# Hybrid decoder layer on 8 cores: the attention of the halo one group of pairs ahead, and x1's high parts ahead of the gates' weights

## The chip, the cores and the metric

The kernel runs on 8 cores of one Trainium2 chip. The metric is the device time of the slowest core, in microseconds (us). The engines are named as in the profile: PE is TensorE (PEld its weight loads), DVE is VectorE, ACT is ScalarE, POOL is GpSimd, SP is SyncE, which issues all DMAs.

## The reference

One layer, with SEQ = 2048, D_MODEL = 1024, 16 query heads and 2 key heads of 64, a window of 128 and D_FF = 2816, everything in float32:

```python
qkv = x @ w_qkv + b_qkv
logits = scores - slopes * dist                      # window of 128 keys, else -inf
m = jnp.maximum(jnp.max(logits, -1), sink)
probs = exp(logits - m) / (sum(exp(logits - m)) + exp(sink - m))
mix = (probs @ v) @ w_o
x = layer_norm(ALPHA * x + mix, ln1_g, ln1_b)        # "x1"
ple = (p @ ple_w) * sigmoid(x @ ple_gate_w + ple_gate_b)
h = causal_depthwise_conv(x @ w_up, conv_w, conv_b)  # CONV_WIDTH = 3
ffn = (gelu(h[..., :D_FF]) * h[..., D_FF:]) @ w_down
x = layer_norm(ALPHA * x + ffn + ple, ln2_g, ln2_b)
```

## The kernel before

Each core computes 256 tokens (two blocks b of 128) for all features. The convolution looks two tokens back, so each core also computes x1 for the two tokens in front of its own: the halo. The halo is attended to apart from the tokens, with small tiles (16 rows are 2 tokens by 8 pairs).

Every large product is made three times in a reduced format: a number is split into a high part (names ending in h, written by ACT by a copy) and a low part (names ending in l, the difference, written by DVE or POOL), and PE multiplies high by high, high by low and low by high (`mm3`, L313 to L316). So each weight unit of 128x1024 passes through a DMA into `raw`, a copy on ACT (`high`, L706), a subtraction on DVE (`low`, L915) or POOL (`lows`, L1248, one 128x1024 unit after the other in the order of the table ORDER), and then PE. There are six slots of `raw` and six of high and low parts (w0h, w0l to w5h, w5l); a slot is loaded again when the low part in it is done. `low_on_vector` gives DVE the odd units of w_o ("o") and of the gate ("g"), and POOL the even ones.

No scheduler sets the order: each engine has its list of instructions written out by hand, and semaphores join the lists. The stages around the change:

Attention runs over 8 pairs j of query heads, two pairs (a group) at a time. On PE a group is `scores(j)`, `scores(j + 1)`, the projection of the queries of the next two pairs (`project_q`, half of the second one behind the transposes), `turn_prob` (probabilities transposed, L408), `turn_rden` (reciprocals of the denominators transposed, L443) and `weigh_v` (L429). DVE makes logits (L951), adds biases to the queries (`add_q`, L937), takes their low parts (`low_q`, L942), copies the turned probabilities of block 1 (`prob_out`, L975) and divides the outputs (`divide_o`, L982; `low_o`, L986). ACT takes the exponentials (L732), the queries' high parts (`q_high`), and copies the turned probabilities of block 0 (`prob_out`), the turned reciprocals (`rden_out`) and the outputs' high parts (`o_high`).

The halo's attention starts when all 8 query blocks are done. `halo_queries` on ACT gathers its queries (hqh, hql), `halo_scores` on PE (L453) multiplies them with the keys, DVE makes logits (L1029) and the exponents' biases (L1036, L1039), ACT the exponentials (`halo_exps`, L749, L751), PE turns them (`halo_turn_prob`, L462, L464), DVE copies them (L1044, L1045), PE weighs the values (`halo_weigh_v`, L472, L474), DVE divides (L1053) and PE turns the result (`halo_turn_o`, L480). In the kernel before this stands on PE behind the third group: halo scores, scores of pairs 6 and 7, four groups of embedding products (`embed`, L497, three products each), the turned probabilities of pair 6 and of block 0 of pair 7, the halo's turning and weighing, block 1 of pair 7.

After the output projection the layer norm gives zn, which PE turns block by block (`turn_x1`, L543). ACT scales a turned block to its high part (`high_x1`, L844), DVE scales it too and takes the low part (`add_x1`, L1125; `low_x1`, L1134), and PE multiplies it with the gate's weights of unit k (`gates(k)`, L564 and L570 for k = 0, else L314 to L316). Between the x1 blocks ACT copies the gate's weights three units ahead (`high("g", k + 3)`). Gate unit 3 lies in slot 5 (w5), 4 in w0, 5 in w1, 6 in w2. The halo's own mean and variance are products with ones (`halo_mean`, L548).

The last and longest stage is the feed-forward part, over 22 blocks of features.

## Time and profile before

| | |
|---|---|
| median of the runs shown | 322.23 us (321.83 to 322.63) |
| the profiled execution, its own time | 321.05 us |
| its span, on the slowest core (core 6) | 319.3 us |
| spans of the 8 cores | 318.6 to 319.3 us |
| granted clock of PE, mean of a core | 0.992 to 0.997 of full speed |
| busy: PE, DVE, ACT, POOL | 307.9, 206.2, 182.5, 178.8 us |

The span runs from the first to the last instruction of a core. The profile has start times and durations of instructions. Those of PE are pipelined and their ends modelled, so that two products that start 0.12 us apart each show 0.28 us; how long PE needed for a piece is read from one start to the next. An idle time in brackets is one that the model of ends leaves over; a shorter pause than a duration shows as none.

### The profile page before, as it was taken

The numbers are of one execution on the slowest core, as the hardware profiler recorded it, in microseconds if no ns is written. First come the engines' busy times: TensorE is split into PE (matmuls) and PEld (weight loads), VectorE is DVE, ScalarE is ACT, GpSimd is POOL, SyncE is SP. The second block draws the span as 40 slices with busy tenths as digits, with TensorE's granted clock in tenths as the row PEclk, the third lists the DMA queues.
The fourth block names the chain that finished last, engine by engine and source line by source line (L and its number), as shares of the span: only waits on it lengthen the run. The fifth ranks groups of instructions, "written<-read, shape, count | busy, mean of one in ns | idle before, by whom it ended". The sixth has DMA issues, their size and how long they took to land.

```text
span 319.3 us, 5876 instructions; the slowest of 8 cores (318.6 to 319.3 us)
## 1 busy us (share of the span) xinstructions
PE 307.9 (96%) x2225; PEld 283.7 (89%) x2225; DVE 206.2 (65%) x392; ACT 182.5 (57%) x329; POOL 178.8 (56%) x98
## 2 busy tenths in 40 slices
PE   7999999999998999999999999999999999999991
PEld 7989999879996788999999999999999999999980
DVE  1777767869976656355577666666666766663465
ACT  4659878787315719785555555555555555555400
POOL 1024752509920626999997566666555556598510
PEclk9999999999999999999999999999999999999998
DMA  7999814407393097656645666655554556454003
GB/s 195 282 330 284 265 55 125 130 6 200 83 293 150 12 309 232 182 189 199 197 135 197 199 199 199 197 199 197 189 185 145 178 196 221 132 172 170 0 2 131
DMA packets 16332, 55.57 MB, mean 174 GB/s; under 512 B 1952, under 2 KB 2096, under 8 KB 16304
## 3 DMA queue, kind: packets, MB, share of 16 engines
q1 hardware_dynamic: 16304, 55.19, 54.9%
q8 instruction: 18, 0.29, 0.4%
q14 instruction: 10, 0.08, 0.1%
HBM read 54.13 MB, written 1.05 MB: 173 GB/s over the span
## 4 chain that ended last, share of the span: by engine, by line
PE 86%; DMA 4%; SPq 3%; DVE 2%; ACT 1%; POOL 1%; issue 1%; DVEq 1%
PE bank L314 26%; PE bank L316 26%; PE bank L315 25%; DMA raw<-w_q 4%; PE bank L429 2%; PE bank L408 2%; SPq L283 1%; PE bank L388 1%; POOL w5l L1257 1%; PE bank L526 1%; PE bank L564 1%; PE bank L543 1%; PE bank L443 1%; DVE prob L951 0%; DVEq L913 0%
## 5 line engine op out<-in xcount | busy, mean ns | idle before, releaser
L885 ACT ACTIVATE tap<-bank,cols 128x256 f32<-128x256 f32 x44 | 24.8, 564 | 60.6 <-PE bank L316 60.6
L1190 DVE SCALAR_TENSOR_TENSOR tap<-bank,cols,tap 128x256 f32<-128x256 f32 x44 | 21.3, 484 | 54.2 <-ACT tap L885 54.2
L1257 POOL TENSOR_TENSOR w5l<-raw,w5h 128x1024 fp32r<-128x1024 f32 x14 | 34.2, 2442 | 25.1 <-ACT w5h L704 25.1
L1257 POOL TENSOR_TENSOR w2l<-raw,w2h 128x1024 fp32r<-128x1024 f32 x14 | 34.6, 2472 | 22.4 <-ACT w2h L704 22.4
L1257 POOL TENSOR_TENSOR w0l<-raw,w0h 128x1024 fp32r<-128x1024 f32 x13 | 31.3, 2408 | 13.2 <-ACT w0h L704 13.2
L1257 POOL TENSOR_TENSOR w3l<-raw,w3h 128x1024 fp32r<-128x1024 f32 x13 | 33.2, 2555 | 5.9 <-ACT w3h L704 5.8
L316 PE MATMUL bank<-x1h,w5l 128*128 128x258 f32 x88 | 24.9, 283 | 0.0
L315 PE MATMUL bank<-x1l,w5h 128*128 128x258 f32 x88 | 24.9, 283 | 0.0
L314 PE MATMUL bank<-x1h,w5h 128*128 128x258 f32 x88 | 24.8, 282 | 0.0
L1192 DVE SCALAR_TENSOR_TENSOR bank<-bank,cols,tap 128x256 f32<-128x256 f32 x44 | 21.7, 493 | 3.3
L919 DVE TENSOR_TENSOR w1l<-raw,w1h 128x1024 fp32r<-128x1024 f32 x10 | 23.5, 2349 | 0.0
L919 DVE TENSOR_TENSOR w4l<-raw,w4h 128x1024 fp32r<-128x1024 f32 x10 | 23.3, 2332 | 0.0
L316 PE MATMUL bank<-x1h,w0l 128*128 128x258 f32 x80 | 22.7, 284 | 0.0
L314 PE MATMUL bank<-x1h,w3h 128*128 128x258 f32 x80 | 22.7, 283 | 0.0
L316 PE MATMUL bank<-x1h,w2l 128*128 128x258 f32 x80 | 22.6, 283 | 0.0
L314 PE MATMUL bank<-x1h,w0h 128*128 128x258 f32 x80 | 22.6, 282 | 0.0
L314 PE MATMUL bank<-x1h,w2h 128*128 128x258 f32 x80 | 22.6, 282 | 0.0
L315 PE MATMUL bank<-x1l,w0h 128*128 128x258 f32 x80 | 22.6, 282 | 0.0
L315 PE MATMUL bank<-x1l,w3h 128*128 128x258 f32 x80 | 22.6, 282 | 0.0
L315 PE MATMUL bank<-x1l,w2h 128*128 128x258 f32 x80 | 22.5, 281 | 0.0
L316 PE MATMUL bank<-x1h,w3l 128*128 128x258 f32 x80 | 22.4, 280 | 0.0
L704 ACT ACTIVATE w4h<-raw 128x1024 fp32r<-128x1024 f32 x15 | 15.9, 1059 | 5.7 <-DMA raw<-w_gate 3.2
(351 smaller groups left out, 1060.7 us busy)
## 6 DMA issues: line engine op xcount, KB each, us to landing
raw<-w_up SPq DMA_DIRECT2D x44, 512.0 KB, 6.4
raw<-w_down SPq DMA_DIRECT2D x22, 512.0 KB, 4.9
raw<-w_o SPq DMA_DIRECT2D x8, 512.0 KB, 3.9
raw<-w_gate SPq DMA_DIRECT2D x8, 512.0 KB, 6.2
front<-first_in SPq DMA_DIRECT2D x8, 385.0 KB, 8.8
raw<-w_q SPq DMA_DIRECT2D x6, 512.0 KB, 13.5
raw<-w_ple SPq DMA_DIRECT2D x2, 512.0 KB, 5.1
g_b<-ln_g SPq DMA_DIRECT2D x2, 512.0 KB, 7.6
```

What stands on the lines that cost most here:

```text
L283: sp.dma_start(front[:, k, :], first_in[k, :, 0:FIRST_W + NK]).then_inc(first_in_ok[k], 16)
L314: pe.matmul(o, a[0], b[0], start=start, stop=False, skip_group_check=True)
L315: pe.matmul(o, a[0], b[1], start=False, stop=False, skip_group_check=True)
L316: return pe.matmul(o, a[1], b[0], start=False, stop=stop, skip_group_check=True)
L408: last = pe.transpose(bank[B_S[j % 2][b]][:, (2 * kt + h) * P:(2 * kt + h + 1) * P], prob[j % 2][:, b * KV + h, kt * P:(kt + 1) * P], iden ...
L429: last = pe.matmul(bank[B_PV[j % 2]][h * HD:(h + 1) * HD, first:end], v[:, t, h * HD:(h + 1) * HD], probT[j % 2][:, slots, h * P:(h + 1) * ...
L704: return sc.activation(o, i, ACT.Copy)
L885: sc.activation(tap[a][:, :], up_bank(kind, f)[:, HALO:NQ], ACT.Identity, scale=cols[:, c + 2:c + 3], bias=cols[:, c + 3:c + 4]).then_inc( ...
L919: ve.tensor_tensor(w[1][:, :], raw[u % RAW][:, :], f32(w[0][:, :]), ALU.subtract).then_inc(w_lo_ve, 1)
L1190: ve.scalar_tensor_tensor(tap[a][:, :], src[:, 1:1 + TOK], cols[:, c + 1:c + 2], tap[a][:, :], ALU.mult, ALU.add)
L1192: return ve.scalar_tensor_tensor(src[:, 0:TOK], src[:, 0:TOK], cols[:, c:c + 1], tap[a][:, :], ALU.mult, ALU.add)
L1257: gp.tensor_tensor(w[1][:, :], raw[u % RAW][:, :], f32(w[0][:, :]), ALU.subtract).then_inc(w_lo_gp, 1)
```

## The change

On PE, the first of eight steps of query block 2 goes in front of the scores of pair 1. In the group of pairs 4 and 5, query block 7 runs in one piece ahead of the transposes of probabilities; the halo's scores stand behind these and ahead of `turn_rden`. The reciprocals of group 2 are turned into another bank, the one of the probabilities of pair 4, and so wait for ACT's copy of these. The halo's turning goes between the scores of pairs 6 and 7, its weighing behind the last group of embedding products, with the transposes of pair 7 whole behind it.

On ACT, in the group of pairs 4 and 5, the weights of "o" 0, the query block 7 and both copies of the halo's queries go in front of the two copies of probabilities, and the halo's exponentials in front of the copies of outputs. The copy of the weights "p" 0 goes one group ahead. On DVE, the bias and low part of query block 7 go in front of the copies of probabilities, the halo's logits between these copies and its biases behind them; the low parts of outputs 4 and 5 go between the logits of pair 6 and behind them; the halo's turned probabilities are copied ahead of those of pair 6. POOL takes the low part of "p" 0 in its second group instead of the third.

In the gates, ACT takes x1's high part k + 1 ahead of the gate's weights k + 3, and the last part of the layer norm's scaling after two more instructions.

Line numbers of the changed kernel are higher by 2 to 20 (the halo's logits: L1018 instead of L1029; x1's high part: L848 instead of L844).

```diff
         def rden_bank(group):
-            return bank[B_Q[1] if group < PAIRS // 2 - 1 else B_S[0][0]]
+            return bank[B_Q[1] if group < PAIRS // 2 - 2 else B_S[0][0]]
...
             def scores(j):
+                if j == PAIRS - 2:
+                    pe.wait_ge(rdenT_ok, PAIRS // 2 - 1)
...
             def turn_rden(group):
                 pe.wait_ge(rden_spread, group + 1)
-                if group < PAIRS // 2 - 1:
+                if group < PAIRS // 2 - 2:
                     pe.wait_ge(q_lo, 2 * group + 3)
                 else:
-                    for b in range(TB):
-                        pe.wait_ge(probT_ok[b], PAIRS - 1)
+                    pe.wait_ge(probT_ok[0], 2 * group + 1)
...
             def halo_scores():
                 pe.wait_ge(hq_ok, 2)
-                pe.wait_ge(rdenT_ok, PAIRS // 2 - 1)
...
                 if j == 0:
                     turn_v()
+                    project_q(2, 0, 1)
                 scores(j + 1)
-                project_q(j + 2, 0, KT)
+                project_q(j + 2, int(j == 0), KT)
                 project_q(j + 3, 0, KT // 2)
+                if j == PAIRS - 4:
+                    project_q(j + 3, KT // 2, KT)
                 turn_prob(j)
                 turn_prob(j + 1)
-                project_q(j + 3, KT // 2, KT)
+                if j == PAIRS - 4:
+                    halo_scores()
+                else:
+                    project_q(j + 3, KT // 2, KT)
                 turn_rden(j // 2)
                 for i in (j, j + 1):
                     weigh_v(i)
 
-            halo_scores()
             scores(PAIRS - 2)
+            halo_turn_prob()
             scores(PAIRS - 1)
             for k in range(2):
                 embed(0, 0, k)
-            for k in range(2):
-                embed(0, 1, k)
+            embed(0, 1, 0)
             turn_prob(PAIRS - 2)
-            turn_prob_block(PAIRS - 1, 0)
-            halo_turn_prob()
+            embed(0, 1, 1)
             halo_weigh_v()
-            turn_prob_block(PAIRS - 1, 1)
+            turn_prob(PAIRS - 1)
             halo_turn_o()
...
# ScalarE, for j in range(0, PAIRS - 2, 2)
                 q_high(j + 2)
+                if j == PAIRS - 4:
+                    high("o", 0)
+                    q_high(j + 3)
+                    halo_queries(0)
+                    halo_queries(1)
                 prob_out(j)
                 prob_out(j + 1)
                 if j + 4 < PAIRS:
                     high("q", j + 4)
                     high("q", j + 5)
-                else:
-                    high("p", 0)
-                    high("o", 0)
-                q_high(j + 3)
+                    q_high(j + 3)
...
-                if j == PAIRS - 4:
-                    halo_queries(0)
                 rden_out(j // 2)
+                if j == PAIRS - 6:
+                    high("p", 0)
                 if j == PAIRS - 4:
-                    halo_queries(1)
+                    halo_exps()
                 for i in (j, j + 1):
                     o_high(i)
             exps(PAIRS - 2)
-            exps(PAIRS - 1, 0, 1)
-            halo_exps()
-            exps(PAIRS - 1, 1, TB)
+            exps(PAIRS - 1)
...
# ScalarE, for k in range(KT), behind high_x1(k)
-                if k == 1:
+                if 1 <= k and k + 2 < KT:
+                    high("g", k + 2)
+                if k == 2:
                     normalise_z(3)
-                if k + 3 < KT:
-                    high("g", k + 3)
...
# VectorE, for j in range(0, PAIRS - 2, 2)
                 inverse(j // 2)
-                prob_out(j)
-                prob_out(j + 1)
-                add_q(j + 3)
-                low_q(j + 3)
+                if j == PAIRS - 4:
+                    add_q(j + 3)
+                    low_q(j + 3)
+                    prob_out(j)
+                    halo_logits()
+                    prob_out(j + 1)
+                    halo_sink()
+                else:
+                    prob_out(j)
+                    prob_out(j + 1)
+                    add_q(j + 3)
+                    low_q(j + 3)
                 for i in (j, j + 1):
                     divide_o(i)
-                low_o(j)
+                if j < PAIRS - 4:
+                    low_o(j)
+            logits(PAIRS - 2, 0, 1)
+            low_o(PAIRS - 4)
+            logits(PAIRS - 2, 1, TB)
             low_o(PAIRS - 3)
...
             sum_sink(PAIRS // 2 - 1)
-            prob_out(PAIRS - 2)
             ve.wait_ge(h_turned, 1)
...
+            prob_out(PAIRS - 2)
             ve.wait_ge(h_exp, 1)
...
# GpSimd
+            lows_of = (("q", 4), ("q", 6), ("o", 0), ("o", 1))
             for group in range(PAIRS // 2 - 1):
                 spread_rden(group)
-                lows(UNIT["q", 4] + 2 * group, UNIT["q", 4] + 2 * group + 2)
+                lows(UNIT[lows_of[group]], UNIT[lows_of[group + 1]])
```

`halo_logits()` and `halo_sink()` hold the instructions on the halo's logits and biases that the kernel before had written out, unchanged.

On PE, behind the query blocks of the third group, stood these rows before. L443 turns the reciprocals (rden_b), L429 weighs the values (v), L453 is the halo's scores (hqh, hql) and L388 the first scores of pair 6:

```order
L316 MATMUL bank<-xh,w3l 128x258
L443 MATMUL bank<-ident,rden_b 128x128 x4
L429 MATMUL bank<-probT_94,v 64x256 x2
L429 MATMUL bank<-probT_94,v 64x128 x4
L429 MATMUL bank<-front,v 64x256 x2
L429 MATMUL bank<-front,v 64x128 x4
L453 MATMUL bank<-kh,hqh 128x130 x2
L453 MATMUL bank<-kl,hqh 128x130 x2
L453 MATMUL bank<-kh,hql 128x130 x2
L388 MATMUL bank<-kh,qh 128x256 x2
```

The same place now, with the transposes of the probabilities of pairs 4 and 5 (L410) right behind the last query block:

```order
L316 MATMUL bank<-xh,w3l 128x258
L410 MATMUL bank<-ident,prob_93 128x128 x8
L410 MATMUL bank<-ident,front 128x128 x8
L453 MATMUL bank<-kh,hqh 128x130 x2
L453 MATMUL bank<-kl,hqh 128x130 x2
L453 MATMUL bank<-kh,hql 128x130 x2
L444 MATMUL bank<-ident,rden_b 128x128 x4
L431 MATMUL bank<-probT_94,v 64x256 x2
L431 MATMUL bank<-probT_94,v 64x128 x4
L431 MATMUL bank<-front,v 64x256 x2
L431 MATMUL bank<-front,v 64x128 x4
L390 MATMUL bank<-kh,qh 128x256 x2
```

The halo's scores have moved from behind the weighing to between the transposes and the reciprocals; between them and query block 7 stand 16 transposes now, and were 4 transposes and 12 products (in 4 rows) for each of two pairs.

Further on, PE's place of the halo's turning (L462, L464) and weighing (L472, L474) before. L497 is the last product of the embedding, L408 the transposes of pairs 6 (prob) and 7 (front):

```order
L497 MATMUL bank<-w4h,pl 128x512
L408 MATMUL bank<-ident,prob_93 128x128 x8
L408 MATMUL bank<-ident,front 128x128 x4
L462 MATMUL bank<-ident,hprob 128x16 x2
L464 MATMUL bank<-ident,hprob 2x16 x2
L472 MATMUL bank<-v,hprobT 16x64
L474 MATMUL bank<-v_first,hprobT_first 16x64
L472 MATMUL bank<-v,hprobT 16x64
L474 MATMUL bank<-v_first,hprobT_first 16x64
L408 MATMUL bank<-ident,front 128x128 x4
L480 MATMUL bank<-ident,ho 128x16
```

And now:

```order
L410 MATMUL bank<-ident,prob_93 128x128 x8
L497 MATMUL bank<-w4h,ph 128x512
L497 MATMUL bank<-w4l,ph 128x512
L497 MATMUL bank<-w4h,pl 128x512
L472 MATMUL bank<-v,hprobT 16x64
L474 MATMUL bank<-v_first,hprobT_first 16x64
L472 MATMUL bank<-v,hprobT 16x64
L474 MATMUL bank<-v_first,hprobT_first 16x64
L410 MATMUL bank<-ident,front 128x128 x8
L480 MATMUL bank<-ident,ho 128x16
```

The halo's turning is gone from here (it stands between the two pairs of scores), and three embedding products stand in front of its weighing.

On ACT, the first blocks of x1 before (x1h is its high part, w5h to w1h the gate's weights 3 to 5, zn the layer norm's scaling):

```order
L844 ACTIVATE x1h<-bank,cols 128x256 [waits x1_turned]
L852 ACTIVATE zn<-bank,shift,rstd 128x384
L704 ACTIVATE ple<-bank 128x512 [waits w_used]
L704 ACTIVATE w5h<-raw_54 128x1024 [waits w_used,raw_in5]
L844 ACTIVATE x1h<-bank,cols 128x256 [waits x1_turned]
L852 ACTIVATE zn<-bank,shift,rstd 128x128 [waits zn_ve]
L704 ACTIVATE w0h<-raw_49 128x1024 [waits w_used,raw_in0]
L844 ACTIVATE x1h<-bank,cols 128x256 [waits x1_turned]
L704 ACTIVATE w1h<-raw_50 128x1024 [waits w_used,raw_in1]
```

And now:

```order
L848 ACTIVATE x1h<-bank,cols 128x256 [waits x1_turned]
L856 ACTIVATE zn<-bank,shift,rstd 128x384
L708 ACTIVATE ple<-bank 128x512 [waits w_used]
L848 ACTIVATE x1h<-bank,cols 128x256 [waits x1_turned]
L708 ACTIVATE w5h<-raw_54 128x1024 [waits w_used,raw_in5]
L848 ACTIVATE x1h<-bank,cols 128x256 [waits x1_turned]
L708 ACTIVATE w0h<-raw_49 128x1024 [waits w_used,raw_in0]
L856 ACTIVATE zn<-bank,shift,rstd 128x128 [waits zn_ve]
L848 ACTIVATE x1h<-bank,cols 128x256 [waits x1_turned]
```

Each block of x1 has passed the weights that stood in front of it; the third has passed two copies' worth, since the second passed w5h and it passed w0h and the scaling.

## Rows read from the trace of the kernel before

**Rows 1.** The page's part 1: busy us (share) xinstructions, by engine.

```profile
PE 307.9 (96%) x2225; PEld 283.7 (89%) x2225; DVE 206.2 (65%) x392; ACT 182.5 (57%) x329; POOL 178.8 (56%) x98
```

**Rows 2.** Timeline of PE, 23 to 28 us: start, us, instructions [idle <-releaser].

```profile
23.59 0.38 PE L388 MATMUL bank<-kh,qh 64*128 64x256 f32 x2 [0.17 <-DVE ql L942]
...
27.97 0.36 PE L314 MATMUL bank<-xh,w5h 128*128 128x258 f32 x1 [0.34 <-POOL w5l L1257]
```

**Rows 3.** Timeline of PE, 52 to 68 us.

```profile
52.84 1.03 PE L408 MATMUL bank<-ident,prob 128*128 128x128 f32 x8
...
54.51 0.36 PE L314 MATMUL bank<-xh,w3h 128*128 128x258 f32 x1
...
56.03 0.60 PE L443 MATMUL bank<-ident,rden_b 128*128 128x128 f32 x4
...
58.45 0.33 PE L453 MATMUL bank<-kh,hqh 64*128 64x130 f32 x2
...
58.84 0.33 PE L388 MATMUL bank<-kh,qh 64*128 64x256 f32 x2
...
65.07 0.29 PE L462 MATMUL bank<-ident,hprob 16*128 16x16 f32 x2 [0.16 <-ACT hesink L751]
...
65.79 0.28 PE L472 MATMUL bank<-v,hprobT 128*16 128x64 f32 x2 [0.37 <-DVE hprobT_first L1045]
...
67.39 0.66 PE L443 MATMUL bank<-ident,rden_b 128*128 128x128 f32 x4
```

**Rows 4.** Timeline of PE, 103 to 117 us.

```profile
103.49 0.29 PE L548 MATMUL bank<-front,ones 128*128 128x16 f32 x2
...
103.73 0.47 PE L314 MATMUL bank<-w3h,x1h 128*128 128x512 f32 x1
...
106.59 0.38 PE L543 MATMUL bank<-ident,zn 128*128 128x128 f32 x2
...
107.03 0.47 PE L314 MATMUL bank<-w4h,x1h 128*128 128x512 f32 x1
...
110.11 0.29 PE L548 MATMUL bank<-hsq,ones 128*128 128x16 f32 x2
...
110.25 0.48 PE L314 MATMUL bank<-w5h,x1h 128*128 128x512 f32 x1
...
116.15 0.38 PE L543 MATMUL bank<-ident,zn 128*128 128x128 f32 x2
...
116.28 0.48 PE L314 MATMUL bank<-w1h,x1h 128*128 128x512 f32 x1
```

**Rows 5.** Timeline of POOL, 25 us.

```profile
25.42 2.40 POOL L1257 TENSOR_TENSOR w5l<-raw,w5h 128x1024 fp32r<-128x1024 f32 x1 [0.98 <-ACT w5h L704]
```

**Rows 6.** Timeline of DVE, 54 to 58 us.

```profile
54.79 0.69 DVE L975 COPY front<-bank 128x512 f32<-128x512 f32 x1 [0.18 <-PE bank L408]
...
56.23 0.55 DVE L937 TENSOR_SCALAR bank<-bank,table,bqs 128x258 f32<-128x258 f32 x1 [0.76 <-PE bank L316]
...
57.24 0.43 DVE L942 TENSOR_TENSOR ql<-bank,qh 128x258 fp32r<-128x258 f32 x1 [0.45 <-ACT qh L704]
```

**Rows 7.** Timeline of ACT, 57.9 us.

```profile
57.90 0.22 ACT L704 ACTIVATE hql<-ql 128x16 fp32r<-128x16 f32 x1
```

**Rows 8.** Groups of ACT, 63 to 66 us: busy us, mean ns | idle before.

```profile
L749 ACT ACTIVATE hprob<-hprob,hbias,hal 16x130 f32<-16x130 f32 x2 | 1.0, 479 | 0.0
```

**Rows 9.** Timeline of ACT, 104 and 110 us.

```profile
104.30 1.05 ACT L704 ACTIVATE w0h<-raw 128x1024 fp32r<-128x1024 f32 x1
...
110.31 0.57 ACT L844 ACTIVATE x1h<-bank,cols 128x256 fp32r<-128x256 f32 x1 [1.79 <-PE bank L543]
```

**Rows 10.** Timeline of DVE, 106 to 113 us.

```profile
106.80 2.10 DVE L919 TENSOR_TENSOR w5l<-raw,w5h 128x1024 fp32r<-128x1024 f32 x1
...
111.88 1.22 DVE L919 TENSOR_TENSOR w1l<-raw,w1h 128x1024 fp32r<-128x1024 f32 x1
```

**Rows 11.** Timeline of POOL, 105 us.

```profile
105.42 2.40 POOL L1257 TENSOR_TENSOR w0l<-raw,w0h 128x1024 fp32r<-128x1024 f32 x1 [7.21 <-ACT w0h L704]
```

More of the change, by code:

```diff
@@ L811, in _ @@
                     copy(ps_[0][:, :, :], p_raw[:, :, :]).then_inc(p_hi, 1)
+                rden_out(j // 2)
+                if j == PAIRS - 6:
+                    high("p", 0)
                 if j == PAIRS - 4:
-                    halo_queries(0)
-                rden_out(j // 2)
-                if j == PAIRS - 4:
-                    halo_queries(1)
+                    halo_exps()
                 for i in (j, j + 1):
@@ L942, in low_q, with logits @@
                 ve.tensor_tensor(ql[:, j, :], q_bank(j)[:, 0:NQ], f32(qh[:, j, :]), ALU.subtract).then_inc(q_lo, 1)
-            def logits(j):
+            def logits(j, first=0, end=TB):
                 ve.wait_ge(qk_ps, j + 1)
@@ L948, in logits @@
                     ve.wait_ge(prob_turned, TB * (j - 1))
-                for b in range(TB):
+                for b in range(first, end):
                     for h in range(KV):
@@ L1010, in _, with halo_logits, halo_sink @@
             low_q(1)
+            def halo_logits():
+                ve.wait_ge(h_qk, 1)
+                for h in range(KV):
+                    last = ve.tensor_tensor_reduce(hprob[0:HR, h, :], bank[B_HS[h]][0:HR, 0:HK],
+                                                   hal[0:HR, H_DIST:H_DIST + HK], 1.0, hsink[0:HR, h:h + 1],
+                                                   ALU.add, ALU.max, hm[0:HR, h:h + 1])
+                last.then_inc(h_read, 1)
+            def halo_sink():
+                own()
+                ve.scalar_tensor_tensor(hbias[0:HR, :], hm[0:HR, :], -1.0, hal[0:HR, H_SLOPE:H_SLOPE + KV],
+                                        ALU.mult, ALU.mult)
+                own()
+                ve.tensor_tensor(hsmx[0:HR, :], hal[0:HR, H_SINK:H_SINK + KV], hbias[0:HR, :], ALU.add).then_inc(h_max, 1)
             for j in range(0, PAIRS - 2, 2):
```

12 lines of the change are left out of this document (removed).

## The prediction

> **What bounds the kernel now.** I read the page's busy shares first. TensorE (PE) is busy for 307.9 of 319.3 us, 96% [rows 1], so an edit can only gain what PE stands still, or stands still unseen between instructions that the page counts as busy. The list of PE's waits comes next: the longer ones are at the start of the kernel and ahead of the first block of x1, where no edit reaches. That leaves the timeline of PE at the edited places, where I read start times, since modelled ends overlap. Four idle times are shown: 0.17 us ahead of the second pair's scores and 0.34 us ahead of query block 3 [rows 2], then 0.16 us ahead of the halo's turned probabilities and 0.37 us ahead of its weighing [rows 3]. Two more are unseen, in the gates. After two transposes of zn the gates' first product normally starts 0.13 us later (116.15 to 116.28), but 0.44 us later at 106.59 to 107.03. After the halo's mean product it normally starts 0.14 us later (110.11 to 110.25), but 0.24 us later at 103.49 to 103.73 [rows 4]. So the unseen stalls are 0.31 + 0.10 = 0.41 us. All that the edited stages stand still is 0.17 + 0.34 + 0.53 + 0.41 = 1.45 us, 0.45% of the span; from there to the end PE is the bound and hands on what it is given.
>
> **Part 1, first three products of query block 2 ahead of the second pair's scores.** They fill the 0.17 us. But the next wait, 0.34 us, ends when GpSimd (POOL) has the low parts of block 3 at 25.42 + 2.40 = 27.82 [rows 2, 5], and POOL was itself waiting for ScalarE's (ACT's) copy. Nothing there moves, so query block 3 starts at 27.97 as before and the wait grows to 0.5 us: gain 0. A core whose weights come earlier could gain up to 0.17, so the bounds are 0 and 0.17; the time is that of the slowest core, and I take 0.
>
> **Part 2, the halo's scores one group ahead.** Costs first; the last query block now runs in one piece.
>
> - The sixteen transposes of probabilities, behind half of query block 7 before, now stand behind all of it and start half a block later than 52.84. Half a block is 56.03 - 54.51 = 1.52 us of which about 0.08 is the change-over back from transposes (an estimate); so they start at 54.28, and they last 54.51 - 52.84 = 1.67 us [rows 3]. PE is at the halo's scores at 55.95.
> - These need the low parts of the halo's queries. The chain before was VectorE (DVE) bias at 56.23, 0.20 us after PE's next instruction at 56.03, low parts at 57.24 for 0.43 us, then ACT's copy of 0.22 us [rows 3, 6, 7]. That copy stood in a queue (57.90) and now stands in none: 0.20 + 1.01 + 0.43 + 0.22 with 0.04 to 0.08 for each of two hand-overs is 1.96 us. From 54.28 this gives 56.24: a new stall of 0.29 us.
> - The scores take 58.84 - 58.45 = 0.39 us, to 56.63. The turning of the reciprocals now needs a bank that ACT's copy of probabilities frees, and that copy is queued behind the halo's. DVE's copy of the same shape is 0.69 us [rows 6]; I take 0.6 to 0.7 for ACT's, from 56.1: new stall 0.1 us.
> - DVE has the halo's logits in front of the second copy. They start at 56.85, take about 0.55, and the copy 0.69: 58.1, and PE wants it at 56.75 + 0.5 + 0.9 = 58.15. A tie: 0 to 0.05.
> - What goes: the change-over inside the query block, 0.08 us.
>
> So the scores of pair 6 start 0.29 + 0.10 + 0.02 - 0.08 = 0.33 us late, at 59.17 instead of 58.84. Queued behind the two new PE waits are the weighing of pairs 4 and 5 and then those scores; who waits for them is DVE's logits, which now come without the halo's pieces in front and between (two of about 0.5 us), so DVE ends its sixth and seventh pair at 64.2 as before.
>
> Gains: from the scores of pair 6 to the last turning of reciprocals PE took 67.39 - 58.84 = 8.55 us [rows 3]. The two waits, 0.16 + 0.37 = 0.53 us, go. Their covers now: DVE's biases behind its copy (58.1, and about 0.5 us) and ACT's exponentials, 1.0 us for the two [rows 8], let the halo's probabilities be ready near 59.6 to 59.7, and PE comes for them behind pair 6's scores, at 59.9. DVE copies the turned ones behind its logits, near 64.7, and PE, with pair 7's scores and four groups of embedding products in front, comes at about 65.0. That is some 0.3 us of room each, estimates both; if it is missing, the lack comes straight back. The probabilities of pair 7 are turned in one piece, which saves change-overs like the one above: I put 0.15 us on two of them, an estimate. Sum 0.68 us. Net of part 2: 0.33 - 0.68 = -0.35 us.
>
> Bounds of the new waits: nothing (if the chain has shorter hand-overs than read, and what goes is then all gain, -0.76), or each of them at its whole length: 0.29 + 0.60 + 0.69 = 1.58 us, net +0.8. The rows are nearest to 0.41.
>
> ACT's copy for the first embedding weights moves one group ahead and stands in front of two copies of outputs, of which it holds up the first by less than 0.5 us; DVE takes that one only after its own second division, so I cost it at nothing. POOL's low parts and the loads that SyncE issues behind them come earlier; no load moves past another.
>
> **Part 3, x1's high parts in front of the gates' weights.** The third high part was queued behind two weight copies (1.05 us each [rows 9]) and started long after its block was turned. In front of them it is ready before the gates want it, and so is the second: the whole 0.41 us goes. The weight copies move behind by 0.5 to 3 us; the earliest that PE asks for any is one whole gate block, over 3 us, later, so that costs nothing by itself. The last block's scaling is far from wanted.
>
> There is one catch. DVE's low parts of a gate weight took 2.10 us at 106.80 against 1.22 us at 111.88 [rows 10]; the long one ran beside POOL's of 105.42 to 107.82 and ended 1.08 us after it [rows 11]: it stood until POOL was done. The Trainium skill, "SBUF — State Buffer", section "SBUF: two separate sides", says that a VectorE operation with two SBUF inputs and a GpSimd operation take a common pair of ports as an exclusive lock, for the whole instruction. By that rule whoever starts first wins, and the change makes the starts a near tie twice; this trace agrees with the rule. From the rows: DVE begins a low part 111.88 - 110.31 = 1.57 us after ACT's high part starts. POOL begins 105.42 - 104.30 = 1.12 us after ACT's weight copy starts [rows 9 to 11], which now comes right behind the high part, 0.47 to 0.57 us after its start: 1.59 to 1.69. DVE is 0.02 to 0.12 us ahead, at about 105.3 and again at about 111.5. I take DVE first both times and the full 0.41. Bounds: 0.41 and 0.
>
> **Sum.** 0 - 0.35 - 0.41 = -0.76 us. The profiled execution took 321.05 us (span 319.3), so it would take 320.3. The median of the runs shown, 322.23, lies 1.18 above the profiled one; from it the forecast is 321.5 us, 0.24% less. A measurement of this kernel can tell some 2% from no change, so this is "within 2%".
>
> **Rivals.**
> - *POOL takes the ports first.* For it: 0.02 us is less than such starts vary. Then the first DVE low part ends at 105.3 + 2.4 + 1.1 = 108.8, as before (108.90), and gate block 3, wanted at 109.84, starts about 0.13 late. The second ends at 111.5 + 2.4 + 1.1 = 115.0, the next x1 block is split by 116.1, and gate block 5 is wanted at 116.28 - 0.41 = 115.87: some 0.27 late. 0.40 of the 0.41 are lost: 321.9 us. The Trainium skill's rule just named is what would do this. Against it: DVE is ahead in the rows.
> - *The halo's waits come in series (slower).* PE's query block, DVE, ACT, PE's halo scores, DVE's logits and copy, PE's weighing, all one behind another, in front of the scores of pair 6. It decides once the new waits pass 0.41 + 0.76 = 1.17 us; at their whole length, 1.58, the kernel is 0.4 us slower: 322.6 us. For it: a wait for ACT and one for DVE are added where PE shows none. Against: most of ACT's and DVE's copies run beside each other.
> - *No effect.* The covers of the two removed waits are missing (DVE's sixteen logits end when they did), so 0.53 us come back in front of the halo's weighing, and the gates keep most: 322.23 + 0.33 - 0.15 - 0.41, near 322.0, or 322.4 if the unseen stalls in the gates are change-over and no wait. Against: the 0.3 us of room, and the 0.13 and 0.14 us in [rows 4] where ACT had been in time.
>
> **How the numbers follow.** The forecast gets 0.55, POOL first 0.17, no effect 0.15, series 0.13. The times run from 321.5 to 322.6; the low bounds of parts 2 and 3 (-0.76, -0.41) and 0.17 for part 1 give 320.9. The runs shown differ by 0.8 us among themselves, which I add by half on either side: 320.5 to 323.0. All cases lie within 2%; 0.01 each remains for something that I have not seen.
>
> **What would show it.** Right: no idle time of PE at the halo's turning and weighing; a small new one, near 0.3, ahead of the halo's scores, and 0.1 ahead of the turning of reciprocals of group 2; scores of pair 6 at 59.2 and the output projection 0.35 us earlier than before; 0.13 us from zn's transposes to gate block 2; DVE's low part of gate 3 at 1.2 us with POOL's longer; the wait for block 3's low parts grown to 0.5. Wrong: low parts of 2 us or more in both places; more than 0.8 us of idle PE between 55 and 59 us; idle PE near 65 us; query block 3 starting earlier on the slowest core.

## The result and the profile after

The changed kernel takes 320.66 us (median of 37 runs) where the kernel before took 321.92 us in 36 runs beside it: a ratio of 0.9962, 95% interval 0.9951 to 0.9974, that is 1.2 us less (0.8 to 1.6). This is "within 2%", as forecast, and a little faster. Executions of every kernel in which cores of a die show a clock of 0.81 to 0.96 and which take 4% or more longer are left out of the ratios and of the counts below.

The page of after, busy shares; its slowest core is core 5, with a span of 318.5 us against 319.3:

```profile
PE 307.4 (97%) x2225; PEld 283.2 (89%) x2225; DVE 204.0 (64%) x392; ACT 182.8 (57%) x329; POOL 180.8 (57%) x98
```

PE's list of waits on the same core (in total, times, longest):

```profile
PE bank L506 <- POOL ones L1257: 1.0, 1, 1.0
PE bank L335 <- ACT wf L708: 0.9, 1, 0.9
PE bank L564 <- ACT x1h L848: 0.7, 1, 0.7
PE bank L543 <- ACT zn L856: 0.5, 1, 0.5
PE bank L314 <- DVE w3l L936: 0.3, 1, 0.3
```

The four waits of [rows 2, 3] are gone from it: those of the scores, of query block 3, of the halo's turning (L462) and of its weighing (L472). What took the place of the last two is not in the list either. It has to be read from start times, in PE's timeline where the halo's scores (L453) and the turning of the reciprocals (L444) now stand:

```profile
53.62 1.04 PE L410 MATMUL bank<-ident,prob 128*128 128x128 f32 x8
54.49 1.04 PE L410 MATMUL bank<-ident,front 128*128 128x128 f32 x8
55.57 0.33 PE L453 MATMUL bank<-kh,hqh 64*128 64x130 f32 x2
...
56.13 0.63 PE L444 MATMUL bank<-ident,rden_b 128*128 128x128 f32 x4
56.69 1.09 PE L431 MATMUL bank<-probT,v 128*64 128x256 f32 x12
57.61 1.04 PE L431 MATMUL bank<-front,v 128*64 128x256 f32 x12
58.58 0.38 PE L390 MATMUL bank<-kh,qh 64*128 64x256 f32 x2
...
59.50 0.29 PE L462 MATMUL bank<-ident,hprob 16*128 16x16 f32 x2
...
59.77 0.39 PE L390 MATMUL bank<-kh,qh 64*128 64x256 f32 x2
...
64.57 0.29 PE L472 MATMUL bank<-v,hprobT 128*16 128x64 f32 x2
...
66.61 0.66 PE L444 MATMUL bank<-ident,rden_b 128*128 128x128 f32 x4
```

No row shows idle time, yet two stalls are there. Before, PE went from the first of the sixteen transposes to the next product in 54.51 - 52.84 = 1.67 us [rows 3]; here it takes 55.57 - 53.62 = 1.95: a stall of 0.28 us. The halo's scores took 0.39 us before [rows 3]; here the reciprocals come 56.13 - 55.57 = 0.56 us behind them, 0.17 us more. Of these some 0.08 us are a wait for ACT, and 0.09 us are there without any wait, as query_copy_behind shows below. What PE waited for is in ACT's and DVE's timelines:

```profile
55.29 0.23 ACT L708 ACTIVATE hql<-ql 128x16 fp32r<-128x16 f32 x1 [0.17 <-DVE ql L946]
55.41 0.58 ACT L708 ACTIVATE probT<-bank 128x512 f32<-128x512 f32 x1
...
58.78 0.18 ACT L753 ACTIVATION_READ_ACCUMULATOR hprob<-hprob,hbias,hal 16x1 f32 x1
58.87 0.19 ACT L755 ACTIVATE hesink<-hsmx 16x2 f32<-16x2 f32 x1
```
```profile
54.83 0.43 DVE L946 TENSOR_TENSOR ql<-bank,qh 128x258 fp32r<-128x258 f32 x1 [0.45 <-ACT qh L708]
...
56.72 0.67 DVE L979 COPY front<-bank 128x512 f32<-128x512 f32 x1
...
63.77 0.18 DVE L1062 COPY hprobT<-bank 128x32 f32<-128x32 f32 x1
63.87 0.17 DVE L1063 COPY hprobT_first<-bank 2x32 f32<-2x32 f32 x1
```

ACT's copy of the low parts ends at 55.52 and the halo's scores start 0.05 us behind it; its copy of the probabilities ends at 55.99 and the reciprocals start 0.14 us behind it. DVE's copy ends at 57.39, 0.22 us before the weighing asks for it at 57.61. On the other side, the halo's exponentials are done at 59.06, 0.44 us before PE turns them, and the turned copies at 64.04, 0.53 us before PE weighs with them. The room is larger than the 0.3 us forecast.

In the gates, PE, then DVE and POOL:

```profile
102.70 0.29 PE L548 MATMUL bank<-front,ones 128*128 128x16 f32 x2
102.85 0.48 PE L314 MATMUL bank<-w3h,x1h 128*128 128x512 f32 x1
...
105.70 0.38 PE L543 MATMUL bank<-ident,zn 128*128 128x128 f32 x2
105.84 0.47 PE L314 MATMUL bank<-w4h,x1h 128*128 128x512 f32 x1
```
```profile
104.47 1.22 DVE L923 TENSOR_TENSOR w5l<-raw,w5h 128x1024 fp32r<-128x1024 f32 x1
...
110.70 1.22 DVE L923 TENSOR_TENSOR w1l<-raw,w1h 128x1024 fp32r<-128x1024 f32 x1
```
```profile
104.50 3.46 POOL L1276 TENSOR_TENSOR w0l<-raw,w0h 128x1024 fp32r<-128x1024 f32 x1 [7.04 <-ACT w0h L708]
...
110.72 3.45 POOL L1276 TENSOR_TENSOR w2l<-raw,w2h 128x1024 fp32r<-128x1024 f32 x1 [2.24 <-ACT w2h L708]
```

Of [rows 4], the 0.24 us is 0.15 us now and the 0.44 us is 0.14. DVE was first in both ties, by 0.03 and 0.02 us (and by 0.02 to 0.03 us on each of the 64 profiled cores of the kernels that have this order on ACT and DVE), and POOL's 2.40 us [rows 11] became 3.46 and 3.45: it stood for about 1.05 us of DVE's 1.22.

**Where the time went, by stretches.** Start times on PE cut each core's span into six stretches. The marks are the first products of query block 3, of the scores of pair 6, of the last turning of reciprocals (L444), of gate block 0 and of the feed-forward. Each number is the median over the eight cores of one profiled execution, in us.

| kernel | start to query block 3 | to scores of pair 6 | to last reciprocals | to gate block 0 | to feed-forward | to the end | span |
|---|---|---|---|---|---|---|---|
| before | 27.48 | 30.80 | 8.55 | 32.80 | 24.80 | 194.52 | 318.90 |
| after | 27.26 | 31.21 | 8.02 | 32.80 | 24.37 | 194.38 | 318.10 |
| after_again | 27.94 | 31.22 | 8.02 | 32.79 | 24.38 | 194.65 | 319.00 |
| part1_alone | 27.62 | 30.81 | 8.55 | 32.80 | 24.79 | 194.27 | 319.00 |
| part2_alone | 28.05 | 31.26 | 8.02 | 32.79 | 24.79 | 194.34 | 319.25 |
| part3_alone | 27.74 | 30.80 | 8.55 | 32.80 | 24.38 | 194.28 | 318.70 |
| part1_undone | 27.69 | 31.21 | 8.03 | 32.77 | 24.38 | 194.23 | 318.35 |
| gpsimd_first | 27.73 | 31.21 | 8.02 | 32.78 | 24.67 | 194.62 | 319.25 |
| halo_copy_late | 27.88 | 31.63 | 8.02 | 32.78 | 24.37 | 194.37 | 319.15 |
| reciprocals_first | 27.98 | 31.35 | 8.03 | 32.78 | 24.37 | 194.41 | 318.95 |
| turned_copy_behind | 27.70 | 31.21 | 8.35 | 32.77 | 24.37 | 194.36 | 319.00 |
| query_copy_behind | 27.85 | 31.40 | 8.03 | 32.80 | 24.37 | 194.32 | 318.85 |

The four inner stretches mostly repeat within 0.05 us between cores and kernels, so they can weigh an edit of 0.1 us. The first and the last can't: they differ by over 0.5 us between executions and cores. The experiments below are read in this table first, and by their ratios second.

The medians hide two things. From query block 3 to query block 4, where no edit changes the order of PE, PE takes 8.69 or 8.70 us on 66 of the 96 cores and 8.75 to 8.78 on the other 30, in eleven of the twelve kernels; this alone moves a median of the second column by up to 0.07 us. And one core, core 2 of part1_alone, took 34.30 us to gate block 0, where no other took over 33.11. Both are taken up below.

**Part 2 in pieces.** Counted from query block 6, which lies behind that place, the way to the scores of pair 6 repeats to 0.01 us on the eight cores of every kernel. The pieces are from start to start on PE, medians of the eight cores in us, and the other kernels repeat them to 0.02 us where their edits don't reach:

| piece | before | after | difference |
|---|---|---|---|
| query block 6 | 3.00 | 3.00 | 0 |
| query block 7 | 1.45 + 1.53 | 2.89 | -0.08 |
| sixteen transposes of pairs 4 and 5 | 1.66 | 1.95 | +0.29 |
| halo's scores | 0.39 | 0.56 | +0.18 |
| turning of the reciprocals | 0.53 | 0.56 | +0.03 |
| weighing of pairs 4 and 5 | 1.89 | 1.89 | 0 |
| **query block 6 to the scores of pair 6** | 10.44 | 10.85 | +0.41 |
| scores of pairs 6 and 7 | 1.58 | 0.92 + 0.91 | +0.25 |
| halo's turning, before with the wait of 0.37 behind it | 0.72 | 0.27 | -0.44 |
| embedding products and transposes of pair 6 | 3.89 | 3.88 | -0.01 |
| transposes of pair 7, before with the wait of 0.16 | 0.77 + 0.59 | 1.02 | -0.33 |
| halo's weighing and last turning | 1.02 | 1.02 | 0 |
| **scores of pair 6 to the last reciprocals** | 8.55 | 8.02 | -0.53 |

So the transposes of pair 7 in one piece save 0.33 - 0.16 = 0.17 us beside their wait. The halo's turning, which now stands between the scores of pairs 6 and 7, costs these 0.25 us and is itself 0.07 us shorter beside its wait.

### The profile page after: what moved, and what is told of

Its sections match the earlier page's. It is cut to its first block, busy times and chain, and to the rows that moved or that the text cites. A ratio compares the mean times of both kernels' runs of the same rounds, so it can differ in the third digit from the quotient of the medians.

```text
span 318.5 us, 5876 instructions; the slowest of 8 cores (317.6 to 318.5 us)
## 1 busy us (share of the span) xinstructions
PE 307.4 (97%) x2225; PEld 283.2 (89%) x2225; DVE 204.0 (64%) x392; ACT 182.8 (57%) x329; POOL 180.8 (57%) x98
## 2 busy tenths in 40 slices
DMA packets 16332, 55.57 MB, mean 174 GB/s; under 512 B 1952, under 2 KB 2096, under 8 KB 16304
## 3 DMA queue, kind: packets, MB, share of 16 engines
HBM read 54.13 MB, written 1.05 MB: 173 GB/s over the span
## 4 chain that ended last, share of the span: by engine, by line
PE 90%; DMA 4%; DVE 1%; SPq 1%; DVEq 1%; ACT 1%; issue 0%; POOL 0%
PE bank L314 27%; PE bank L316 26%; PE bank L315 26%; DMA raw<-w_q 4%; PE bank L431 2%; PE bank L410 2%; PE bank L390 2%; SPq L283 1%; PE bank L497 1%; PE bank L526 1%; PE bank L564 1%; PE bank L444 1%; PE bank L543 1%; DVEq L917 0%; DVE stats L1086 0%
## 5 line engine op out<-in xcount | busy, mean ns | idle before, releaser
L1276 POOL TENSOR_TENSOR w2l<-raw,w2h 128x1024 fp32r<-128x1024 f32 x14 | 35.7, 2551 | 24.7 <-ACT w2h L708 24.7
L1276 POOL TENSOR_TENSOR w0l<-raw,w0h 128x1024 fp32r<-128x1024 f32 x13 | 32.4, 2489 | 13.7 <-ACT w0h L708 13.7
L708 ACT ACTIVATE w3h<-raw 128x1024 fp32r<-128x1024 f32 (+1 forms) x17 | 17.1, 1007 | 3.8 <-PE bank L316 2.1
```

Of the source, the lines that this page charges most:

```text
L708: return sc.activation(o, i, ACT.Copy)
L1276: gp.tensor_tensor(w[1][:, :], raw[u % RAW][:, :], f32(w[0][:, :]), ALU.subtract).then_inc(w_lo_gp, 1)
```

## The experiments

**The parts, each alone, and all together again.** part1_alone is the kernel before with

```diff
+                    project_q(2, 0, 1)
                 scores(j + 1)
-                project_q(j + 2, 0, KT)
+                project_q(j + 2, int(j == 0), KT)
```

part3_alone is the kernel before with

```diff
-                if k == 1:
+                if 1 <= k and k + 2 < KT:
+                    high("g", k + 2)
+                if k == 2:
                     normalise_z(3)
-                if k + 3 < KT:
-                    high("g", k + 3)
```

part2_alone is the changed kernel with both of these taken back; after_again is the changed kernel itself.

> Only the first three products of query block 2 go ahead of the second pair's scores; all else as before. Theory A (the gain shows wherever the low parts of block 3 are not late): from the first scores to query block 3 PE takes 5.4 us on most cores instead of 5.5 to 5.7, and the later stretches stay as before (30.80, 8.55, 32.80, 24.80 us): 0.1 to 0.25 us less, a ratio of 0.9995. Rival, as forecast: the wait for block 3's low parts grows by what is filled and query block 3 starts no earlier: 0.

> Only the halo's attention goes one group ahead, with its copies. Theory A, by the trace of the changed kernel: from query block 3 to the scores of pair 6 31.21 us instead of 30.80 (+0.41), from there to the last turning of reciprocals 8.02 instead of 8.55 (-0.53), the gates as before (24.80): 0.12 us less, a ratio of 0.9996. Rival: the forecast's size, -0.35 us, which would need the second stretch at 7.87.

> Only ACT's order in the gates is changed. Theory A: from gate block 0 to the feed-forward part 24.37 us instead of 24.80, all other stretches as before: 0.43 us less, a ratio of 0.9987; DVE's low part of gate 3 takes 1.2 us and POOL's beside it 3.4. Rival (the pauses are change-over between shapes and no wait): 24.80 stays.

> The changed kernel as it is, on this chip and beside its parts. Theory A: the three parts add up in the stretches: -0.2, +0.41, -0.53, 0.00 and -0.43 us, some 0.8 us less, a ratio of 0.9976. Rival: the whole is worth more than its parts (the ratio measured so far, 0.9962, is 1.2 us less), so that a stretch behind the gates is shorter as well.

Measured: part1_alone 322.44 us, ratio 1.0016 (0.9988 to 1.0044); part2_alone 321.79 us, 0.9991 (0.9980 to 1.0001); part3_alone 322.18 us, 0.9995 (0.9980 to 1.0011); after_again 321.53 us, 0.9976 (0.9958 to 0.9993). None of the three parts alone can be told from no change by its time; the stretches tell them apart. Part 2 costs 0.41 us in front of the scores of pair 6 (10.85 us from query block 6; the 0.46 of the table is five cores with the longer way to query block 4), and gives back 0.53 behind them. Part 3 gives 0.42 in the gates and changes no other inner stretch. In the changed kernel the three terms stand side by side: +0.41, -0.53, -0.43, together -0.55 us. The rival's shorter stretch behind the gates isn't there (194.65 us against 194.52). Part 1 changes no inner stretch. It shows once, as a cost: on core 4 of part1_alone the weights of query block 2 came late, and PE stood on them ahead of the scores of pair 1. These take 0.91 us, which before would have passed inside that wait:

```profile
24.83 0.36 PE L314 MATMUL bank<-xh,w4h 128*128 128x258 f32 x1 [1.87 <-POOL w4l L1255]
```

**A fall of the clock that part 2 takes away.** Core 2 of part1_alone has the 34.30 us. From 68.13 to 71.54 us PE was granted half of its clock there, 1.2 GHz instead of 2.4. The rows give the stretch, its length, PE's busy time, the granted clock and the share and GB/s of the DMAs; behind them PE's timeline:

```profile
64.50:68.13 3.63, 3.10 (x27) 1.00 0.00 0
68.13:71.54 3.41, 3.41 (x25) 0.50 0.03 7
```
```profile
67.90 1.80 PE L429 MATMUL bank<-probT,v 128*64 128x256 f32 x12
69.48 1.93 PE L429 MATMUL bank<-front,v 128*64 128x256 f32 x12
71.34 0.47 PE L314 MATMUL bank<-oh,w5h 128*128 128x258 f32 x1
```

The weighing of pairs 6 and 7 took 71.34 - 67.90 = 3.44 us, and 1.89 us on core 3 (67.43 to 69.32): 1.5 us lost. Right before the clock fell PE had run the halo's turning and weighing, with the two waits of [rows 3], 0.17 and 0.37 us here. No other profiled core has such a fall inside the kernel. But it lowers the mean clock of a core to 0.989 (half of 3.41 us is 0.5% of 320.7), and the mean clocks of all executions show a gap: a core has 0.990 or less, or 0.992 or more.

| kernel | executions | with a core at 0.990 or less |
|---|---|---|
| before, beside the experiments | 66 | 37 |
| part1_alone | 11 | 8 |
| part3_alone | 11 | 7 |
| the nine runs with part 2 (after, after_again, part2_alone and all below) | 101 | 0 |

In before such a core took 319.9 to 322.7 us, median 320.5, the others 319.2, and it was the slowest one in 33 of the 37 executions. The median of those 37 is 322.45 us, of the other 29 321.71, of all 66 322.14. So part 2 takes some 0.4 us off the median of before that no stretch of the table shows, while part1_alone and part3_alone keep the fall and its cost. Over the cores without it the median span is 319.2 us in before, 319.2 in part2_alone, 319.05 in part1_alone, 318.6 in part3_alone and 318.65 in after_again, near what the stretches say (0.12, 0.1, 0.43 and 0.65 us less). That all these cores fell at the same place is not shown, as only one was profiled; nor is what in part 2 takes the fall away, the waits that are gone or the small products of the halo that no longer stand together.

**Part 1 undone** in the changed kernel (the first diff the other way).

> The changed kernel with the first three products of query block 2 behind the second pair's scores again. Theory A: from the first scores to query block 3 5.5 to 5.7 us instead of 5.4, all else as in the changed kernel: some 0.2 us more than it. Rival, as forecast: the same time as the changed kernel.

Measured: 321.16 us, ratio 0.9961 (0.9944 to 0.9979). It isn't told from the changed kernel, whose interval covers it. Over the profiled cores of the kernels up to reciprocals_first in the table, from the first pair's scores to query block 3 the median is 5.54 us with part 1 (48 cores) and 5.66 without (32). Of these, the low parts of block 3 held PE back (it started within 0.2 us of their end) in 15 of 48 and in 10 of 32; where they didn't, it is 5.43 and 5.54. So part 1 saves about 0.1 us there on most cores, which the spread of 0.5 us in the whole start hides.

**GpSimd first.** DVE drains three times (`own()` is a drain) ahead of two of its low parts, so that POOL takes the ports first:

```diff
+                if k in (0, 2):
+                    for _ in range(3):
+                        own()
                 if k in (0, 2, 4):
                     low("g", k + 3)
```

> The changed kernel with DVE held back by three drains (some 0.2 us) ahead of the low parts of gate 3 and gate 5, so that POOL's low part starts first. Theory A (one of the two stands for the other's whole instruction): both of DVE's low parts last over 3 us instead of 1.22, POOL's 2.4 instead of 3.46; from gate block 0 to the feed-forward part 24.37 becomes 24.6 to 24.8 us. Rival (they only slow each other, or it doesn't matter who starts): low parts of at most 2 us and 24.37 to 24.4.

Measured: 321.40 us, ratio 0.9974 (0.9957 to 0.9991). The gates' stretch is 24.67 us instead of 24.37, 0.30 longer; the rival was priced at 0.40. POOL's, then DVE's timeline, core 0:

```profile
104.87 2.40 POOL L1279 TENSOR_TENSOR w0l<-raw,w0h 128x1024 fp32r<-128x1024 f32 x1 [7.03 <-ACT w0h L708]
...
111.11 2.40 POOL L1279 TENSOR_TENSOR w2l<-raw,w2h 128x1024 fp32r<-128x1024 f32 x1 [2.02 <-ACT w2h L708]
```
```profile
105.11 3.23 DVE L923 TENSOR_TENSOR w5l<-raw,w5h 128x1024 fp32r<-128x1024 f32 x1 [0.18 <-issue]
...
111.35 3.24 DVE L923 TENSOR_TENSOR w1l<-raw,w1h 128x1024 fp32r<-128x1024 f32 x1 [0.18 <-issue]
...
117.41 1.22 DVE L923 TENSOR_TENSOR w3l<-raw,w3h 128x1024 fp32r<-128x1024 f32 x1
```

POOL starts 0.24 us ahead and keeps its 2.40 us; DVE's 1.22 us becomes 3.23, ending 1.07 us behind POOL's end. The same two instructions with the starts the other way round gave 1.22 and 3.46. Each time the first keeps its time, and the second grows by what is left of the first, less 0.13 to 0.15 us: by 2.01 where 2.16 us were left, by 1.06 where 1.19 were left, and before by 0.88 where 1.02 were left [rows 10, 11]. That is the exclusive lock of the Trainium skill, "SBUF — State Buffer", section "SBUF: two separate sides", and all three cases agree with it. PE pays ahead of two of its blocks: from zn's transposes to gate block 5 it is 0.36 us instead of 0.13 on this core, and from the halo's mean to gate block 3 0.22 instead of 0.14 (median of the cores).

```profile
115.42 0.38 PE L543 MATMUL bank<-ident,zn 128*128 128x128 f32 x2
115.78 0.47 PE L314 MATMUL bank<-w1h,x1h 128*128 128x512 f32 x1
```

**The halo's copy late.** ACT copies a buffer onto itself between the halo's high parts and its low parts, which puts these 0.4 us later:

```diff
                     halo_queries(0)
+                    sc.wait_ge(q_lo, PAIRS)
+                    copy(v_tmp[:, :], v_tmp[:, :])
                     halo_queries(1)
```

> The changed kernel with an added copy of 128x386 (some 0.4 to 0.5 us) on ACT between the query's low part and the halo's copy of it. Theory A (PE's new wait is the end of this chain, and nothing behind it has room): the halo's scores start 0.4 to 0.5 us later against query block 3, and the scores of pair 6 as much; from query block 3 to there 31.6 to 31.7 us instead of 31.21, and nothing comes back in the next stretch (8.02). Rival (ACT's copies of the probabilities set the pace, the halo's has room): 31.21 to 31.3.

Measured: 321.48 us, ratio 0.9981 (0.9961 to 1.0002). The halo's scores start 28.61 us after query block 3 instead of 28.20, the scores of pair 6 at 31.63 instead of 31.21, and the next stretch is 8.02 as before. All of it comes through and none comes back, so the chain from the last query block over DVE and ACT to the halo's scores is what PE waits for there. In pieces, the way from query block 6 to the scores of pair 6 is 11.26 us instead of 10.85, all of it ahead of the halo's scores.

**The reciprocals first.** If the halo's scores wait for ACT, something else could go in front of them. PE turns the reciprocals ahead of them, ACT's first copy of probabilities goes ahead of the halo's low parts, and DVE's logits behind both copies:

```diff
-                if j == PAIRS - 4:
-                    halo_scores()
-                else:
+                if j < PAIRS - 4:
                     project_q(j + 3, KT // 2, KT)
                 turn_rden(j // 2)
+                if j == PAIRS - 4:
+                    halo_scores()
...
                     halo_queries(0)
-                    halo_queries(1)
                 prob_out(j)
+                if j == PAIRS - 4:
+                    halo_queries(1)
...
                     prob_out(j)
+                    prob_out(j + 1)
                     halo_logits()
-                    prob_out(j + 1)
```

> The changed kernel with the turning of the reciprocals ahead of the halo's scores on PE, ACT's copy of the probabilities of pair 4 between the two copies of the halo's queries, and the halo's logits on DVE behind both copies of probabilities. Theory A: one of the two new waits (0.28 and 0.17 us) covers the other; PE waits once, 0.28 us, ahead of the turning: from query block 3 to the scores of pair 6 31.05 to 31.1 us instead of 31.21, the next stretch 8.02. Rival (the halo's exponentials now come late for their turning): the 0.15 us come back there, 8.15 or more.

Measured: 321.09 us, ratio 0.9966 (0.9951 to 0.9981), and 31.35 us in its stretch instead of 31.21. From query block 6 it is 10.93 us instead of 10.85 on all cores, so 0.08 us are the edit's and the rest is the longer way to query block 4, which five cores have here. Either way it is longer, and the theory fell. PE's and ACT's timelines, core 3:

```profile
55.15 1.04 PE L410 MATMUL bank<-ident,front 128*128 128x128 f32 x8
56.38 0.63 PE L444 MATMUL bank<-ident,rden_b 128*128 128x128 f32 x4 [0.20 <-ACT probT L708]
56.94 0.33 PE L453 MATMUL bank<-kh,hqh 64*128 64x130 f32 x2
```
```profile
55.66 0.58 ACT L708 ACTIVATE probT<-bank 128x512 f32<-128x512 f32 x1
56.14 0.22 ACT L708 ACTIVATE hql<-ql 128x16 fp32r<-128x16 f32 x1
```

The bank of the reciprocals is the one that ACT's copy frees. PE comes for it at 55.15 + 0.87 = 56.02, the copy ends at 56.24, and PE starts at 56.38: one stall of 0.36 us. The new wait is longer than either of the two that it was to cover, since ACT's list still has the query's and the halo's high parts in front of that copy. In pieces, the transposes take 0.16 us more than in the changed kernel (1.24 for the last eight instead of 1.08), the halo's scores 0.08 less (0.48 instead of 0.56), and the rest is the same: +0.08.

**ACT's second copy behind the probabilities.** Of that, ACT's part alone:

```diff
                     halo_queries(0)
-                    halo_queries(1)
                 prob_out(j)
+                if j == PAIRS - 4:
+                    halo_queries(1)
```

> The changed kernel with ACT's copy of the halo's low queries behind its copy of the probabilities of pair 4; PE's and DVE's orders stay. Theory A (PE's two new waits are two ends of one ACT queue): the halo's scores start 0.4 us later against query block 3 (28.6 instead of 28.2), the wait ahead of the reciprocals (0.17) goes, and the second copy of DVE, behind the halo's logits, now comes late: scores of pair 6 at 31.4 to 31.6 instead of 31.21. Rival (ACT's copy of the probabilities alone holds PE): 31.05 to 31.1.

Measured: 321.30 us (one run; before 322.16). PE's and ACT's timelines, core 3:

```profile
55.96 0.33 PE L453 MATMUL bank<-kh,hqh 64*128 64x130 f32 x2 [0.23 <-ACT hql L708]
...
56.44 0.66 PE L444 MATMUL bank<-ident,rden_b 128*128 128x128 f32 x4
```
```profile
55.21 0.58 ACT L708 ACTIVATE probT<-bank 128x512 f32<-128x512 f32 x1
55.69 0.22 ACT L708 ACTIVATE hql<-ql 128x16 fp32r<-128x16 f32 x1
```

The halo's scores start 0.2 us later, half of what was expected of that step. ACT's copy of the probabilities ends at 55.79, 0.65 us before the reciprocals are turned, so PE doesn't wait for it there. Still the reciprocals come 0.48 us behind the halo's scores and not 0.39: the step from these products (64 rows of keys) to transposes of 128 rows takes 0.09 us more than the step to pair 6's scores did. So of the 0.17 us in the changed kernel only 0.08 are a wait. From query block 6 the scores of pair 6 come at 11.01 us, 0.16 later, and ACT's copies of the halo's queries in front of those of the probabilities are worth that 0.16 us.

**The turned copies behind the probabilities.** DVE's part, in front of the last projection:

```diff
+            prob_out(PAIRS - 2)
             ve.wait_ge(h_turned, 1)
...
-            prob_out(PAIRS - 2)
```

> The changed kernel with DVE's copies of the halo's turned probabilities behind its copy of pair 6's again. Theory A (the removed wait has only some 0.5 us of room: the copies end at 64.04 and PE comes at 64.57): they end 0.6 to 0.7 us later and PE waits some 0.2 to 0.3 us ahead of the halo's weighing, so that the stretch from the scores of pair 6 to the last turning of reciprocals takes 8.2 to 8.35 instead of 8.02 us. Rival (the exponentials of pair 7, not this copy, set PE's pace there): 8.02 to 8.05.

Measured: 321.11 us (one run; before 322.16). The stretch to the last reciprocals is 8.35 us instead of 8.02. DVE's and PE's timelines, core 2:

```profile
65.04 0.69 DVE L979 COPY probT<-bank 128x512 f32<-128x512 f32 x1
...
65.75 0.17 DVE L1064 COPY hprobT_first<-bank 2x32 f32<-2x32 f32 x1
```
```profile
65.97 0.28 PE L472 MATMUL bank<-v,hprobT 128*16 128x64 f32 x2 [0.27 <-DVE hprobT_first L1064]
```

The wait of [rows 3] is back at 0.27 us of its 0.37, though the halo's attention is still one group ahead. So 0.33 of the 0.53 us that part 2 gives comes from the order of two DVE instructions; the one group of lead without it gives the other 0.20.

## Why the prediction came out as it did, step by step

- **Part 1: 0. The value stands within 0.1 us, its reason only in part.** It rested on PE waiting at 27.97 for the low parts of block 3, to 0.5 us more. That wait is there in a third of the cores, and not on the slowest one of after: POOL had started at 24.50 there instead of 25.42 [rows 5], and query block 3 began at 27.37 with nothing idle ahead of it. This is what the prediction had named as a sign against itself. But the kernel before has such cores too (27.02 to 28.04 over its eight), and after_again's median is 27.94, so the shift is not the edit's.
- **Part 2, the new waits: +0.33 forecast, +0.41 measured.** The first wait, 0.29 forecast, is 0.28 to 0.29. The second, 0.10 forecast, is 0.08; the 0.09 us of the change of shape behind the halo's scores stood in no term, as the forecast took their 0.39 us from a place where scores followed scores. These 0.09 us are the miss. The forecast put pair 6's scores 31.20 us after query block 3 (59.17 - 27.97), and 31.21 came: that is luck. Core 6, whose page was read, took 30.87 us there, 0.07 more than its neighbours and all of it between query blocks 3 and 4, and this made up for the missing term. For the same reason the halo's scores came at 28.20 where 28.27 was forecast. From the end of ACT's copy to PE's start 0.14 us pass in one place and 0.05 in the other, where 0.04 to 0.08 was taken.
- **Part 2, what goes: 0.68 forecast, 0.53 measured.** The two waits of [rows 3] are gone. The 0.15 us for the transposes of pair 7 in one piece, an estimate, came too: 0.17. But the same edit makes new changes of shape, and the forecast put them at nothing: the halo's turning between the scores of pairs 6 and 7 costs these 0.25 us, of which 0.07 come back in the turning itself. This is the step that failed. Part 2 is worth -0.12 us in the stretches, not -0.35: 0.15 for this, 0.08 for the change of shape behind the halo's scores.
- **Part 3: -0.41 forecast, -0.43 measured.** The two unseen stalls were waits and went. DVE won both near ties, by 0.03 and 0.02 us where 0.02 to 0.12 was forecast. Losing them costs 0.30 us, not 0.40: gate block 5 comes 0.22 late where 0.27 was priced, and block 3 0.08 where 0.13 was.
- **Sum: -0.76 forecast, -0.55 in the inner stretches, -1.2 (0.8 to 1.6) in the many runs, -0.8 (0.2 to 1.4) in after_again beside its own runs of before.** With part 1's 0.1 us the stretches give 0.65. The fall of the clock, gone with part 2, gives some 0.4 more of the median. The forecast has no term for the clock at all, so that its 0.76 lies near the 0.8 is luck as well. Together they make some 1.05 us, which lies in both intervals. The clocks of before in the runs beside the changed kernel are not on record, so for those 1.2 us the share of the clock is carried over from the other runs and not shown.
- **Rivals.** POOL first didn't happen, but its mechanism is real. What spoke for it, that 0.02 us is less than such starts vary, fell: the two starts kept their order on all 64 cores. The waits did come in series; halo_copy_late shows that each 0.1 us there costs 0.1 us. At 0.37 us they stayed far under the 1.17 us from which the kernel would be slower. "No effect" fell with the 0.44 and 0.53 us of room.

## What to carry to other kernels

When one engine is 97% busy, the gain of an order is what that engine stands still, and much of that isn't in the list of waits (here 0.53 us of what went was listed, 0.43 wasn't): compare the distance between two starts with the same pair of instructions where nothing was late. Count every change of shape that an edit makes beside those that it saves; here they were 0.25 and 0.09 us against 0.17. Price an edit on more than one core, from the last mark in front of it. And look at the slowest core's mean clock over many executions: a fall that no profile of before had caught was worth as much as a whole part of the edit.

## What the runs showed of the hardware that was not expected

- A stretch of 3.41 us at half of PE's clock, in the middle of a kernel in which PE is busy for 97% of the time, cost its core 1.5 us. By the mean clocks, a core had it in 52 of 88 executions of the kernels with the old order around the halo, and in none of 101 with the new one.
- From the end of ACT's copy of the probabilities to PE's start 0.14 to 0.15 us pass, and 0.05 us from the copy of the halo's low parts, on every core where PE waited for them. By these two, a chain of five hand-overs is uncertain by some 0.4 us (an estimate, five times 0.09).
- The profile counted the stalls of 0.28 and 0.08 us as busy, and of one of 0.36 us it showed 0.20.
- A near tie of 0.02 us between DVE and POOL decides over 1.05 us of the one or 2.0 us of the other, and it fell the same way in both places on all 64 cores.
